# Second block: the first branch gate computed in three passes from split weights, and the query norm moved into the copies of the logits

## The chip, the core and the metric

The kernel runs as one program on one core of a Trainium2 chip. The metric is the device time of one execution in microseconds; the median of three executions before the change is 2667.74 us (2667.19 to 2668.96). The engines are named as in the profile: PE multiplies matrices, PEld is its weight load, DVE is the vector engine, ACT the scalar (activation) engine, POOL and SP issue transfers among other things.

## The reference, cut to what matters

Three transformer blocks run one after the other on 256 tokens of width 1024, all in float32. The change lies in the second block, after its first norm:

```python
xn = _rmsnorm(x, mix_norm[l])
h = xn @ w_in[l]
lru_x, lru_gate, q, k, v, qi, ki, wi, gate_a, gate_b = _split_cols(h)
ua = _causal_dwconv(lru_x, ...)
ya = _rg_lru(ua, ...)                      # a = exp(log_a); u = sqrt(-expm1(2 log_a)) * (i * ua); scan
ya = (ya * jax.nn.gelu(lru_gate)) @ w_lru_br[l]
qh = _rmsnorm(q.reshape(b, s, 8, 128), q_norm[l])     # per head
kh = _rmsnorm(k.reshape(b, s, 2, 128), k_norm[l])
yb = _dsa_attention(qh, kh, vh, qih, ki, wi * 8 ** -0.5, rel_bias) @ w_attn_br[l]
merged = sigmoid(gate_a) * ya + sigmoid(gate_b) * yb
x = x + merged @ w_out[l]
```

In the attention an indexer scores the keys (`qi`, `ki`, `wi`, relu), the best 64 of them are kept, and the logits `qh . kh * 128 ** -0.5` plus a bias go through a softmax. `gate_a` and `gate_b` are products with 1024 columns of `w_in` each.

## The kernel before, in words

Every engine runs its own instruction list, written out by hand in the order in which it stands in the source; semaphores connect them. A plan (`make_plan`) numbers the batches of products that PE makes, the four PSUM banks that they use in turn (kind W), the weight slabs and the slabs that are split. PE opens a bank only when its last user has copied it out (`open_bank` waits for `bank_copied`), and each batch adds one to `products_done`, for which the others wait (`filled`).

Weights come in slabs of 128 x 4096 floats (2 MB) through a ring of three slots; SP issues a slab as soon as PE has finished with the slot's last one. There are two ways to multiply with them. `feature_major` takes the slab as it is, in float32: the profile shows two records for each product of 128x128 with 128x256. `feature_major3` works with split numbers: ACT copies each half of the slab, rounded to fp32r, into a spare area (`high`, line 1855), DVE subtracts the copy from the slab and leaves the rest in the ring (`low`, line 2364), and PE adds three passes (high by high, high by low, low by high), one record each. Its `split_slab` waits for the first half's subtraction, and for the second half's when it comes to it.

In the stage of the change PE makes, in this order: the projections lru_x1, lru_gate, q, kv (three passes), the mean squares of q and k (`qk_ms`, line 1367: five products of `ones_mean` with the squares, which spread the mean over all partitions), qi (three passes), the LRU's two gates (`lru_ri`, line 1376), `kiwi` (line 1380, the indexer's key and weights), `gate_a` (line 1039, plain float32, 64 products in four batches), `wi` (line 1387), the first indexer products (line 1400) between those of `gate_b`, the logits (line 1420), lru_out (three passes), the product of the probabilities and values, and so on.

Beside it ACT runs the sigmoids of `lru_ri` (line 2011), Tanh (line 2022), the decay's Exp (line 2025, a table load ahead of it), three small copies from `kiwi` (lines 2029 and 2030), a Sqrt (line 2032), and then the sigmoids of `gate_a` (line 2036). These write into the area of the decay `l_a`, so the first one waits for the scan (`scan_done`). DVE normalises q and k (lines 2769 and 2770: reciprocal and product for four pieces of q and one of k), multiplies i by ua (line 2776), squares the decay (2778), forms 1 - a^2 with the Tanh (2780), multiplies by the Sqrt (2783) and scans (2785). So from Exp to the first sigmoid of `gate_a` there is one chain: Exp, 2778, 2780, Sqrt, 2783, scan, sigmoid. The bank of `wi` is that of the first batch of `gate_a`: PE's `wi` waits for that sigmoid.

After the last indexer products DVE selects the keys, and between its steps it makes the lru_out slabs' low parts; the logits' copies (line 2059) scale by 128 ** -0.5 on ACT. POOL loads the attention bias by three transfers (lines 2326 and 2330).

Of the kernel before, what the change touches and what calls it, by code (L numbers as in the profile page):

```python
# [31 lines left out]
T, D = 256, 1024  # L32
P = 128
# [186 lines left out]
def make_plan():  # L220
# [35 lines left out]
    p.add("qk_ms", "W" * 5)  # L256
# [3 lines left out]
    p.add("gate_a", "WWWW", [1, 3])  # L260
# [46 lines left out]
def network(nc, dram, out, const_at, col_at, row_at):  # L307
# [138 lines left out]
    bias2_last = AB[:, 2048:4096].rearrange("p (h s) -> p h s", h=8)  # L446
    bias_row = A[3][0:8, 1024:1536]
# [34 lines left out]
    def split_areas(name, s):  # L482

        t_ = {n: twins[n][:, :] for n in ("AB", "A3", "A4", "A5", "A6", "A8")}
        if name in ("lru_x1", "lru_gate", "q", "kv", "qi"):
            if (plan.split0[name] + s - plan.split0["lru_x1"]) % 2 == 0:
                return [(0, twins["AC"][:, 2048:4096]), (2048, t_["A4"])]
            return [(0, t_["A3"]), (2048, twins["xn"][:, :, :].rearrange("p t d -> p (t d)"))]
# [30 lines left out]
    root = [xn_flat[:, 512 * i:512 * i + 512] for i in range(4)] + [tmp[2]]  # L519
# [85 lines left out]
    def filled(eng, name, i, it=0):  # L605

        eng.wait_ge(products_done, plan.done(name, i) + it * len(plan.kinds[name]))
# [103 lines left out]
    def _(sp):  # L711
# [44 lines left out]
        def dense(name, w, n_slabs, c0=0):  # L756
            for s in range(n_slabs):
                load(name, s, two_halves(slot(name, s), k_rows(w, c0 + 512 * s, 512), 512))
# [115 lines left out]
        dense("gate_a", w_in2, 2, 4168)  # L874
# [63 lines left out]
    def _(pe):  # L938
        mm = nc.tensor.matmul

        def open_bank(name, i, it=0):

            w = plan.work(name, i)
            if w >= 4:
                pe.wait_ge(bank_copied[w % 4], w // 4 + it * (plan.kinds[name].count("W") // 4))
            return bank[4 + w % 4]
# [28 lines left out]
        def batch(ins):  # L975
            ins.then_inc(products_done, 1)
# [387 lines left out]
        for i in range(5):  # L1364
            b = open_bank("qk_ms", i)
            src = sq2[:, 2 * i:2 * i + 2, :].rearrange("p c t -> p (c t)") if i < 4 else sqk[:, :]
            batch(mm(b[:, :], ones_mean[:, :], src, start=True, stop=True))
# [14 lines left out]
        for s in range(2):  # L1382
            feature_major("gate_a", 2 * s, s, hT, DC)
# [30 lines left out]
        pe.wait_ge(S["qk_ready"], 5)  # L1414
# [393 lines left out]
    def _(act):  # L1808
# [195 lines left out]
        for i in range(5):  # L2004
            filled(act, "qk_ms", i)
            frees(run(root[i][:, :], work_bank("qk_ms", i)[:, :], ACT.Sqrt, bias=eps_col[:, 0:1]), "qk_ms", i)
# [16 lines left out]
        ins.then_inc(S["tanh_done"], 1)  # L2023
        for c in range(DC):
            ins = run(l_a[:, c, :], l_a[:, c, :], ACT.Exp, scale=nsp8[:, c:c + 1])
        ins.then_inc(S["decay_done"], 1)
        filled(act, "kiwi", 0)
# [11 lines left out]
        for i in range(8):  # L2039
            filled(act, *SCORE_AT[i])  # L2040
            if i >= 2:
                act.wait_ge(S["relu_used"], i - 1)
            else:
                filled(act, "qk_ms", 3)
            n = seen(i // 4)
            run(relu_s[i % 2][:, :, 0:n],
                bank_pair[i % 2][:, :].rearrange("p (d n) -> p d n", d=2)[:, :, 0:n], ACT.Relu, scale=64 ** -0.5)\
                .then_inc(S["relu_done"], 1)
        for i in range(4):
            if i == 2:  # L2050
                high("lru_out", 0)
            at = GATE_B_AT[i]
            filled(act, "gate_b", at)
            frees(run(l_i[:, 2 * i:2 * i + 2, :].rearrange("p g t -> p (g t)"), work_bank("gate_b", at)[:, :],
                      ACT.Sigmoid), "gate_b", at)
        for t in range(TT):
            for m in range(4):
                filled(act, "logits2", 4 * t + m)
                frees(run(att[t][:, 2 * m:2 * m + 2, 0:seen(t)],
                          work_bank("logits2", 4 * t + m)[:, :].rearrange("p (h s) -> p h s", h=2)[:, :, 0:seen(t)],  # L2060
                          ACT.Copy, scale=P ** -0.5), "logits2", 4 * t + m)
# [219 lines left out]
    def _(pool):  # L2281
# [42 lines left out]
        filled(pool, "qi", 1)  # L2324
        src = bass.AP(tensor=skew.tensor, offset=T - 1 - P, ap=[[8 * 512 - 1, P], [512, 8], [1, T]])
        pool.dma_start(bias2_last, src).then_inc(S["bias_in"], 16)
        pool.wait_ge(S["qk_ready"], 5)
# [18 lines left out]
    def _(dve):  # L2346
# [418 lines left out]
        for i in range(5):  # L2765
            a = (q2[:, 2 * i:2 * i + 2, :] if i < 4 else k2[:, :, :]).rearrange("p c t -> p (c t)")
            r = root[i]
            copied(dve, "qk_ms", i)
            link(v.reciprocal(r[:, :], r[:, :]))
            v.scalar_tensor_tensor(a, a, col("q_norm_2" if i < 4 else "k_norm_2"), r[:, :], ALU.mult, ALU.mult)\  # L2770
                .then_inc(S["qk_ready"], 1)
# [4 lines left out]
        link(v.tensor_tensor(l_i[:, :, :], l_i[:, :, :], l_ua[:, :, :], ALU.mult))  # L2776
        dve.wait_ge(S["decay_done"], 1)
        link(v.tensor_tensor(l_tmp[:, :, :], l_a[:, :, :], l_a[:, :, :], ALU.mult))
        dve.wait_ge(S["tanh_done"], 1)
# [9 lines left out]
        for i in range(4):  # L2789
            copied(dve, "lru_gate", i)  # L2790
        v.tensor_tensor(u_high[:, :, :], l_ua[:, :, :], l_g[:, :, :], ALU.mult)
# [512 lines left out]
```

## Time and profile before

| | |
|---|---|
| median of three executions | 2667.74 us |
| the profiled execution's own time | 2668.2 us |
| its span in the trace | 2666.4 us |
| PE busy | 2318.6 us, 87% |
| PEld busy | 1691.5 us, 63% |
| DVE busy | 1345.8 us, 50% |
| ACT busy | 809.5 us, 30% |
| HBM read | 717.68 MB, 270 GB/s over the span |

The shares are means over stages with different limits. Up to about 1171 us the kernel streams the experts' weights and the DMA engines are full; from there on the products follow each other nearly without a gap. What a change in one stage does is read from that stage: which engine works there without a pause, and which wait ends last.

### The profile page before, as it was taken

The page shows a single profiled execution, that of the slowest core. Times are in us where ns is not written, and L with a number is a line of the kernel's source. Part 1 is how long each engine was busy: PE and PEld are TensorE (multiplying, and loading weights), DVE is VectorE, ACT ScalarE, POOL GpSimd, SP SyncE. Part 2 cuts the span into 40 slices and gives each one's busy share as a digit, 9 for nine tenths or more (in the row PEclk, how much of TensorE's full clock was granted, in tenths as well). Part 3 has the DMA queues.
Part 4 walks back from the last instruction along what each step waited for, and adds up shares of the span by engine and source line. Part 5 has one row for each costly group of instructions (what it writes and reads, how often), then busy time and mean ns, then how long its engine had stood idle before and what let it go on. Part 6 is the DMA issues. An engine that isn't in the chain of part 4 may idle for free.

```text
span 2666.4 us, 34786 instructions
## 1 busy us (share of the span) xinstructions
PE 2318.6 (87%) x14408; PEld 1691.5 (63%) x14408; DVE 1345.8 (50%) x1898; ACT 809.5 (30%) x1141; POOL 23.0 (1%) x41
## 2 busy tenths in 40 slices
PE   6999776666667667689999999999999999999999
PEld 5997222121222212159898998888968888887887
DVE  5865100000000000036687776877687777777776
ACT  4342000000000000024454334434674334345433
POOL 1000000000000000000000000000000000000000
PEclk9999878778877787899999999999999999999999
DMA  9948999999999999985445555555505555552553
GB/s 387 353 167 356 407 429 429 428 429 428 429 429 428 428 429 429 428 347 182 172 146 167 186 189 174 189 189 174 190 1 189 190 177 186 189 179 81 183 189 127
DMA packets 219734, 720.23 MB, mean 270 GB/s; under 512 B 8312, under 2 KB 126088, under 8 KB 191600
## 3 DMA queue, kind: packets, MB, share of 16 engines
q1 hardware_dynamic: 217632, 708.87, 68.8%
q0 software_dynamic: 2000, 9.91, 1.0%
q8 instruction: 75, 1.23, 0.2%
q14 instruction: 27, 0.22, 0.0%
HBM read 717.68 MB, written 3.16 MB: 270 GB/s over the span
## 4 chain that ended last, share of the span: by engine, by line
PE 62%; DMA 32%; DVE 3%; SPq 1%; issue 1%; ACT 1%; POOLq 0%; POOL 0%; DVEq 0%; ACTq 0%
PE bank L1494 12%; DMA AB<-in_w_up_e 11%; DMA AB<-in_w_down_e 10%; DMA AB<-in_w_gate_e 9%; PE bank L968 6%; PE bank L969 6%; PE bank L970 6%; PE bank L1496 6%; PE bank_pair L968 5%; PE bank_pair L969 5%; PE bank_pair L970 5%; PE bank L1274 2%; PE bank L1039 2%; PE bank L1309 1%; DMA A<-in_w_ada 1%
## 5 line engine op out<-in xcount | busy, mean ns | idle before, releaser
L1496 PEld LDWEIGHTS bank<-HT_r,ring_r 128*128 128x128 f32 x1408 | 264.5, 188 | 62.0
L2663 DVE TENSOR_TENSOR A<-bank,A 128x512 f32<-128x512 f32 x16 | 11.1, 692 | 573.2 <-PE bank L1274 573.2
L1496 PE MATMUL bank<-HT_r,ring_r 128*128 128x256 f32 x1408 | 276.7, 278 | 0.0
L970 PE MATMUL bank<-HT_r,ring_r 128*128 128x256 f32 x904 | 256.4, 284 | 0.0
L2364 DVE TENSOR_TENSOR ring_r<-ring,AB_r 128x2048 fp32r<-128x2048 f32 (+1 forms) x81 | 179.9, 2261 | 53.9 <-ACT AB_r L1855 51.2
L1494 PE MATMUL bank<-HT_r,AB_r 128*128 128x512 f32 x640 | 201.9, 397 | 2.3 <-DVE HT_r L2372 2.3
L1494 PE MATMUL bank<-HT_r,AC_r 128*128 128x512 f32 x640 | 201.0, 395 | 0.0
L2364 DVE TENSOR_TENSOR ring_r<-ring,AC_r 128x2048 fp32r<-128x2048 f32 x66 | 148.5, 2289 | 76.9 <-ACT AC_r L1855 76.8
L2364 DVE TENSOR_TENSOR ring_r<-ring,A_r 128x2048 fp32r<-128x2048 f32 (+1 forms) x80 | 171.6, 2179 | 27.3 <-ACT A_r L1855 27.3
L1274 PE MATMUL bank<-ring,A 128*32 128x512 f32 x768 | 121.9, 764 | 72.3 <-DMA ring<-in_w_up_e 49.6
L2090 ACT ACTIVATE XB<-XB 128x256 f32<-128x256 f32 x112 | 46.8, 418 | 434.1 <-DVE XB L2933 318.4
L969 PE MATMUL bank_pair<-ring_r,XA_r 128*128 128x512 f32 x448 | 174.5, 389 | 0.0
L970 PEld LDWEIGHTS bank<-HT_r,ring_r 128*128 128x128 f32 x904 | 174.1, 193 | 0.0
L1855 ACT ACTIVATE AB_r<-ring 128x2048 fp32r<-128x2048 f32 (+1 forms) x79 | 144.9, 1882 | 59.5 <-PE bank L970 15.7
L970 PE MATMUL bank_pair<-A_r,XB_r 128*128 128x512 f32 x408 | 158.7, 389 | 0.0
L1954 ACT ACTIVATE A<-bank 128x512 f32<-128x512 f32 x16 | 9.6, 597 | 489.9 <-PE bank L1274 489.9
L2405 DVE TENSOR_REDUCE XB<-bank 128x256 f32<-128x512 f32 x176 | 120.9, 687 | 57.3 <-PE bank L1496 57.2
L1855 ACT ACTIVATE AC_r<-ring 128x2048 fp32r<-128x2048 f32 x66 | 123.2, 1916 | 87.5 <-DMA ring<-in_ffn_w_gu 76.3
L968 PE MATMUL bank_pair<-A_r,XA_r 128*128 128x512 f32 x384 | 149.6, 390 | 0.0
L1855 ACT ACTIVATE A_r<-ring 128x2048 fp32r<-128x2048 f32 (+1 forms) x80 | 142.2, 1816 | 12.9 <-DMA ring<-in_w_out 11.4
L1814 ACT ACTIVATE A<-bank 128x256 f32<-128x256 f32 (+2 forms) x56 | 22.9, 414 | 399.8 <-PE bank L1283 298.4
L968 PE MATMUL bank<-HT_r,AB_r 128*128 128x256 f32 x472 | 136.0, 288 | 3.5 <-DVE ring_r L2364 2.3
(579 smaller groups left out, 4690.9 us busy)
## 6 DMA issues: line engine op xcount, KB each, us to landing
ring<-in_ffn_w_gu SPq DMA_DIRECT2D x88, 1024.0 KB, 7.0
ring<-in_w_gate_e SPq DMA_DIRECT2D x24, 2048.0 KB, 35.6
ring<-in_w_up_e SPq DMA_DIRECT2D x24, 2048.0 KB, 32.4
ring<-in_w_in SPq DMA_DIRECT2D x46, 1024.0 KB, 9.7
ring<-in_w_down_e SPq DMA_DIRECT2D x23, 2048.0 KB, 35.7
ring<-in_ffn_w_down SPq DMA_DIRECT2D x40, 1024.0 KB, 6.6
ring<-in_w_up SPq DMA_DIRECT2D x24, 1024.0 KB, 6.6
A<-in_w_ada SPq DMA_DIRECT2D x17, 1024.0 KB, 11.7
```

The source lines that it names most:

```text
L968: mm(out_, lhs[0], rhs[0], start=start, stop=False, skip_group_check=True)
L969: mm(out_, lhs[0], rhs[1], start=False, stop=False, skip_group_check=True)
L970: return mm(out_, lhs[1], rhs[0], start=False, stop=stop, skip_group_check=True)
L1039: last = mm(b[:, f * T:(f + 1) * T], w[:, at:at + P], src[:, k, :], start=(k == 0), stop=(k == n_k - 1))
L1274: last = mm(b[32 * j:32 * j + 32, :], xe_now[:, k, :], w[:, col0:col0 + 512], start=(k == 0), stop=(k == DC - 1), tile_position=(0, 32 * j ...
L1309: last = mm(b[j:j + 32, :], e_hT[:, q * P + 32 * m:q * P + 32 * m + 32], w[:, w_q * D + 512 * half:w_q * D + 512 * half + 512], start=(m = ...
L1494: mm(both, high, h_both[:, :, k, :], start=(k == 0), stop=False, skip_group_check=True)
L1496: last = mm(both[:, 1, :], lows[k - k0], h_high[:, k, :], start=False, stop=(k == DC - 1), skip_group_check=True)
L1855: run(area[:, :], w[:, at:at + area.shape[1]], ACT.Copy).then_inc(S["high_ready"], 1)
L2090: run(f_act[b % 2], f_conv[b % 2], fn).then_inc(S["gelu_done"], 1)
L2364: v.tensor_tensor(twins[f"ring{slot}"][:, part], ring[slot][:, part], area[:, :].bitcast(fp32), ALU.subtract).then_inc(S["low_ready"], 1)
L2405: frees(v.tensor_reduce(dst, both, AX.X, ALU.add), name, i)
```

## The change

Five edits belong together.

- `gate_a` becomes a product in three passes. Its two slabs are loaded by feature halves (256 columns each), split by ACT and DVE into the areas `xn` and `A6`, and multiplied by the split input `h2`. Both slabs use the same two areas, so the copies of the second slab wait for the first slab's two batches.
- The mean squares of q are taken by token: 16 products of a 128x128 piece of the squares with one column of `ones_mean` into one bank of 16 columns, in place of four products of 128x512. `qk_ms` has two batches and no longer five.
- q is not normalised. The 16 columns' root, reciprocal and 128 ** -0.5 (`q_scale`) become the scale of the logits' copies, now one for each head and token tile; both gains are multiplied into k.
- The first logits' copy, the indexer's first two copies, POOL's first bias transfer and DVE's `u_high` wait for `gate_a`'s last batch or the new `qk_ready` counts, because areas are used longer.
- The numbers of waits follow.

```diff
-    p.add("qk_ms", "W" * 5)
+    p.add("qk_ms", "WW")
-    p.add("gate_a", "WWWW", [1, 3])
+    p.add("gate_a", "WWWW", [1, 3], split=2)
...
+        if name == "gate_a":
+            return [(0, twins["xn"][:, :, :].rearrange("p t d -> p (t d)")), (2048, t_["A6"])]
...
-        dense("gate_a", w_in2, 2, 4168)
+        for s in range(2):
+            dst = ring[slot("gate_a", s)][:, :].rearrange("p (a k n) -> p a k n", a=2, k=8)
+            load("gate_a", s, [(dst[:, a, :, :], k_rows(w_in2, 4168 + 512 * s + 256 * a, 256)) for a in range(2)])
... PE
-        for i in range(5):
-            b = open_bank("qk_ms", i)
-            src = sq2[:, 2 * i:2 * i + 2, :].rearrange("p c t -> p (c t)") if i < 4 else sqk[:, :]
-            batch(mm(b[:, :], ones_mean[:, :], src, start=True, stop=True))
+        b = open_bank("qk_ms", 0)
+        for t in range(TT):
+            for h in range(8):
+                last = mm(b[:, 8 * t + h:8 * t + h + 1], sq2[:, h, t * P:(t + 1) * P], ones_mean[:, 0:1],
+                          start=True, stop=True)
+        batch(last)
+        b = open_bank("qk_ms", 1)
+        batch(mm(b[:, :], ones_mean[:, :], sqk[:, :], start=True, stop=True))
...
-            feature_major("gate_a", 2 * s, s, hT, DC)
+            w = split_slab("gate_a", s)
+            for g in range(2):
+                b = open_bank("gate_a", 2 * s + g)
+                for f in range(2):
+                    for k in range(DC):
+                        last = mm3(b[:, f * T:(f + 1) * T], w(2048 * g + 256 * k + f * P, P), h2_parts(k),
+                                   k == 0, k == DC - 1)
+                batch(last)
... ACT
+        def gate_high(s, half):
+            w = loaded(act, "gate_a", s)
+            at, area = halves("gate_a", s)[half]
+            run(area[:, :], w[:, at:at + area.shape[1]], ACT.Copy).then_inc(S["high_ready"], 1)
+        gate_high(0, 0)
+        filled(act, "qk_ms", 0)
+        frees(run(q_scale, work_bank("qk_ms", 0)[:, 0:16], ACT.Sqrt, bias=eps_col[:, 0:1]), "qk_ms", 0)
+        filled(act, "qk_ms", 1)
+        frees(run(root_k[:, :], work_bank("qk_ms", 1)[:, :], ACT.Sqrt, bias=eps_col[:, 0:1]), "qk_ms", 1)
+        gate_high(0, 1)
...
         ins.then_inc(S["tanh_done"], 1)
+        filled(act, "gate_a", 0)
+        gate_high(1, 0)
         for c in range(DC):
             ins = run(l_a[:, c, :], l_a[:, c, :], ACT.Exp, scale=nsp8[:, c:c + 1])
         ins.then_inc(S["decay_done"], 1)
+        filled(act, "gate_a", 1)
+        gate_high(1, 1)
...
-                frees(run(att[t][:, 2 * m:2 * m + 2, 0:seen(t)],
...
+                for d in range(2):
+                    n = 8 * t + 2 * m + d
+                    ins = run(att[t][:, 2 * m + d, 0:seen(t)], work_bank("logits2", 4 * t + m)[:, d * T:d * T + seen(t)],
+                              ACT.Identity, scale=q_scale[:, n:n + 1])
+                frees(ins, "logits2", 4 * t + m)
... POOL
-        filled(pool, "qi", 1)
+        filled(pool, "gate_a", 3)
... DVE
+        low("gate_a", 0, which=(0,))
+        link(v.reciprocal(q_scale, q_scale))
+        low("gate_a", 0, which=(1,))
+        link(v.reciprocal(root_k[:, :], root_k[:, :]))
...
         link(v.tensor_tensor(l_i[:, :, :], l_i[:, :, :], l_ua[:, :, :], ALU.mult))
+        low("gate_a", 1, which=(0,))
         dve.wait_ge(S["decay_done"], 1)
         link(v.tensor_tensor(l_tmp[:, :, :], l_a[:, :, :], l_a[:, :, :], ALU.mult))
+        low("gate_a", 1, which=(1,))
         dve.wait_ge(S["tanh_done"], 1)
```

On ACT, around the decay. Before the change, from the last of the Tanh (XB<-AC) over the decay's Exp (AC<-AC), kiwi's copies (XB<-bank) and the Sqrt (XB<-XB) to the first sigmoid of `gate_a` (AC<-bank):

```order
L2022 ACTIVATE XB<-AC,small 128x256 x7
L2025 ACT_TABLE_LOAD
L2025 ACTIVATE AC<-AC,small 128x256 x8
L2029 ACTIVATE XB<-bank 64x256 [waits products_done]
L2029 ACTIVATE XB<-bank 64x256
L2030 ACTIVATE XB<-bank 8x256
L2032 ACT_TABLE_LOAD
L2032 ACTIVATE XB<-XB 128x2048 [waits mult_in]
L2036 ACT_TABLE_LOAD [waits products_done]
L2036 ACTIVATE AC<-bank 128x512 [waits scan_done]
```

After it, the same stretch; A_r and XA_r are the areas of the split copies:

```order
L2047 ACTIVATE XB<-AC,small 128x256 x7
L2024 ACTIVATE XA_r<-ring 128x2048 [waits slab_loaded2,products_done]
L2052 ACT_TABLE_LOAD
L2052 ACTIVATE AC<-AC,small 128x256 x8
L2024 ACTIVATE A_r<-ring 128x2048 [waits slab_loaded2,products_done]
L2058 ACTIVATE XB<-bank 64x256 [waits products_done]
L2058 ACTIVATE XB<-bank 64x256
L2059 ACTIVATE XB<-bank 8x256
L2061 ACT_TABLE_LOAD
L2061 ACTIVATE XB<-XB 128x2048 [waits mult_in]
L2065 ACT_TABLE_LOAD [waits products_done]
L2065 ACTIVATE AC<-bank 128x512 [waits scan_done]
```

The copy of the second slab's first half now stands between the Tanh and the Exp and waits for a batch of PE (`products_done`); the second half's stands behind the Exp.

On DVE, the same place: before, from k's normalisation (A<-A,cols,XB) over the product of i and ua (A<-A,AC) to the scan (AC<-AC,A).

```order
L2770 SCALAR_TENSOR_TENSOR A<-A,cols,XB 128x512 [waits dve_own]
L2776 TENSOR_TENSOR A<-A,AC 128x2048 [waits bank_copied1,bank_copied0,bank_copied2,bank_copied3,ua_ready]
L2778 TENSOR_TENSOR A<-AC 128x2048 [waits decay_done,dve_own]
L2780 SCALAR_TENSOR_TENSOR XB<-A,XB 128x2048 [waits tanh_done,dve_own]
L2783 TENSOR_TENSOR A<-A,XB 128x2048 [waits mult_out]
L2785 SCALAR_TENSOR_TENSOR AC<-AC,A 128x256 [waits dve_own]
```

After it; ring_r<-ring is a subtraction for a split slab, XA_r and A_r the areas:

```order
L2806 SCALAR_TENSOR_TENSOR A<-A,small,XB 128x512 [waits dve_own]
L2812 TENSOR_TENSOR A<-A,AC 128x2048 [waits bank_copied2,bank_copied1,bank_copied3,bank_copied0,ua_ready]
L2396 TENSOR_TENSOR ring_r<-ring,XA_r 128x2048 [waits high_ready,dve_own]
L2815 TENSOR_TENSOR A<-AC 128x2048 [waits decay_done]
L2396 TENSOR_TENSOR ring_r<-ring,A_r 128x2048 [waits high_ready,dve_own]
L2818 SCALAR_TENSOR_TENSOR XB<-A,XB 128x2048 [waits tanh_done]
L2821 TENSOR_TENSOR A<-A,XB 128x2048 [waits mult_out]
L2823 SCALAR_TENSOR_TENSOR AC<-AC,A 128x256 [waits dve_own]
```

Two subtractions have come in between, one ahead of the squared decay and one behind it.

On PE, behind the last product of kv. Before, the five mean squares (out<-moving operand, weights) and the first record of qi:

```order
L1367 MATMUL bank<-A,ones_mean 128x512 [waits bank_copied1,bank_copied2,bank_copied0,bank_copied3]
L1367 MATMUL bank<-A,ones_mean 128x512 [waits bank_copied1]
L1367 MATMUL bank<-A,ones_mean 128x512 [waits bank_copied2]
L1367 MATMUL bank<-A,ones_mean 128x512 [waits bank_copied3]
L1367 MATMUL bank<-XB,ones_mean 128x512 [waits bank_copied0]
L968 MATMUL bank<-AB_r,AC_r 128x256 [waits bank_copied1,low_ready]
```

After it:

```order
L1372 MATMUL bank<-ones_mean,A 128x1 [waits bank_copied1,bank_copied2,bank_copied0,bank_copied3]
L1372 MATMUL bank<-ones_mean,A 128x1 x15
L1376 MATMUL bank<-XB,ones_mean 128x512 [waits bank_copied1]
L973 MATMUL bank<-AB_r,AC_r 128x256 [waits bank_copied2,low_ready]
L974 MATMUL bank<-AB_r,AC_r 128x256
```

Sixteen products with one column stand where four with 512 stood; the squares are the weights now.

## Rows read from the trace of the kernel before

**Rows 1.** Windows, 1175 to 1350 us: busy us of each engine, granted clock, DMA

```profile
1175.00:1350.00 175.00, 174.97 (x1126) 159.64 (x1125) 120.46 (x166) 82.20 (x118) 5.16 (x7) 1.00 0.54 187
```

**Rows 2.** Timeline of PE: start us, length us, line, operation, count

```profile
1257.63 3.59 PE L1367 MATMUL bank<-A,ones_mean 128*128 128x512 f32 x8
...
1283.80 27.79 PE L1039 MATMUL bank<-HT,ring 128*128 128x256 f32 x128
1311.52 0.61 PE L1387 MATMUL bank<-consts,XB 8*128 8x8 f32 x4
```

**Rows 3.** Timeline of ACT, two stretches, idle before in brackets

```profile
1211.75 0.60 ACT L1990 ACTIVATE XA<-bank 128x512 f32<-128x512 f32 x1 [2.56 <-PE bank L970]
1217.51 0.60 ACT L1990 ACTIVATE XA<-bank 128x512 f32<-128x512 f32 x1 [1.56 <-PE bank L970]
...
1223.77 1.91 ACT L1855 ACTIVATE AC_r<-ring 128x2048 fp32r<-128x2048 f32 x1
...
1284.67 1.28 ACT L2025 ACT_TABLE_LOAD   x1
1285.97 3.30 ACT L2025 ACTIVATE AC<-AC,small 128x256 f32<-128x256 f32 x8
...
1294.02 1.91 ACT L2032 ACTIVATE XB<-XB 128x2048 f32<-128x2048 f32 x1 [2.41 <-DVE XB L2780]
...
1303.09 1.09 ACT L2036 ACTIVATE AC<-bank 128x512 f32<-128x512 f32 x2 [5.86 <-DVE AC L2785]
```

**Rows 4.** Timeline of DVE, two stretches

```profile
1225.71 2.29 DVE L2364 TENSOR_TENSOR ring_r<-ring,AC_r 128x2048 fp32r<-128x2048 f32 x1 [0.54 <-ACT AC_r L1855]
...
1260.46 3.35 DVE L2769 RECIPROCAL XA<-XA 128x512 f32<-128x512 f32 x1 [6.73 <-ACT XA L2006]
...
1289.37 2.29 DVE L2778 TENSOR_TENSOR A<-AC 128x2048 f32<-128x2048 f32 x1 [5.45 <-ACT AC L2025]
1291.70 2.29 DVE L2780 SCALAR_TENSOR_TENSOR XB<-A,XB 128x2048 f32<-128x2048 f32 x1
1295.96 2.29 DVE L2783 TENSOR_TENSOR A<-A,XB 128x2048 f32<-128x2048 f32 x1 [1.98 <-ACT XB L2032]
1298.29 4.77 DVE L2785 TENSOR_TENSOR_SCAN AC<-AC,A 128x256 f32<-128x256 f32 x8
```

**Rows 5.** Line 1113: min, median, max ns; first and last start

```profile
L1113 PE MATMUL bank<-ones,XB x32: 169/250/353, 29.5 to 33.7; 128*128 128x1 f32 x32
```

**Rows 6.** Windows while line 1113 runs, and right after the clock fell

```profile
29.40:31.40 2.00, 2.00 (x21) 2.00 (x20) 0.79 (x2) 1.66 (x1) 0.00 (x0) 1.00 1.05 387
32.00:38.80 6.80, 6.64 (x19) 4.54 (x19) 3.01 (x6) 4.31 (x7) 6.41 (x10) 0.50 1.06 403
```

**Rows 7.** Timeline of PE: two waits in the third block

```profile
1938.55 0.61 PE L1707 MATMUL bank<-consts,A 128*15 128x128 f32 x4 [2.68 <-DVE A L3150]
...
2430.88 0.33 PE L1430 MATMUL bank<-consts,AC 128*128 128x128 f32 x1 [2.34 <-DVE AC L3055]
```

**Rows 8.** Windows around those two waits: granted clock third from the end

```profile
1937.00:1950.00 13.00, 11.45 (x72) 6.67 (x72) 9.30 (x24) 8.15 (x34) 0.00 (x0) 0.74 0.00 0
2429.00:2439.00 10.00, 7.82 (x56) 4.99 (x57) 7.73 (x24) 5.83 (x24) 0.00 (x0) 0.83 0.32 103
```

**Rows 9.** Timeline of ACT, the logits' copies

```profile
1344.49 1.67 ACT L2059 ACTIVATE A<-bank 128x256 f32<-128x256 f32 x4
...
1349.23 0.60 ACT L2059 ACTIVATE XA<-bank 128x512 f32<-128x512 f32 x1 [0.27 <-PE bank L1420]
```

**Rows 10.** Timeline of DVE, first use of those copies

```profile
1352.42 2.28 DVE L2840 TENSOR_TENSOR XA<-XA,AB 128x2048 f32<-128x2048 f32 x1
```

**Rows 11.** Timeline of PE, second slab of the LRU's output product

```profile
1361.60 0.39 PE L968 MATMUL bank<-AB_r,HT_r 128*128 128x256 f32 x1 [0.90 <-DVE ring_r L2364]
```

**Rows 12.** DMA issues, 1180 to 1360 us: KB each, us to landing

```profile
ring<-in_w_in SPq DMA_DIRECT2D x18, 1024.0 KB, 7.4
...
AB<-bias_rows POOLq DMA_DIRECT2D x1, 1024.0 KB, 10.9
```

More of the change, by code:

```diff
@@ L446, in network @@
     bias2_last = AB[:, 2048:4096].rearrange("p (h s) -> p h s", h=8)
+    q_scale, gain_qk = narrow(16), narrow(1)
     bias_row = A[3][0:8, 1024:1536]
@@ L518, in network @@
     xn_flat = xn[:, :, :].rearrange("p t d -> p (t d)")
-    root = [xn_flat[:, 512 * i:512 * i + 512] for i in range(4)] + [tmp[2]]
+    root_k = tmp[2]
     w_o_areas = [AB if len(split_areas(f"w_o{h}", 0)) == 1 else XA for h in range(2)]
@@ L1413, in _ @@
         feature_major("gate_b", 0, 1, hT, DC, batches=GATE_B_AT[2:4])
-        pe.wait_ge(S["qk_ready"], 5)
+        pe.wait_ge(S["qk_ready"], 2)
         for t in range(TT):
@@ L2002, in _ @@
         copy_out("kv", 1, v2[:, :, :].rearrange("p t n -> p (t n)"))
-        for i in range(5):
-            filled(act, "qk_ms", i)
-            frees(run(root[i][:, :], work_bank("qk_ms", i)[:, :], ACT.Sqrt, bias=eps_col[:, 0:1]), "qk_ms", i)
+        def gate_high(s, half):
[8 more added lines that the diff above has]
+        gate_high(0, 1)
         def ri(i):
@@ L2043, in _ @@
             else:
-                filled(act, "qk_ms", 3)
+                filled(act, "gate_a", 3)
             n = seen(i // 4)
@@ L2055, in _ @@
                       ACT.Sigmoid), "gate_b", at)
+        act.wait_ge(S["qk_ready"], 1)
         for t in range(TT):
@@ L2058, in _ @@
                 filled(act, "logits2", 4 * t + m)
-                frees(run(att[t][:, 2 * m:2 * m + 2, 0:seen(t)],
-                          work_bank("logits2", 4 * t + m)[:, :].rearrange("p (h s) -> p h s", h=2)[:, :, 0:seen(t)],
-                          ACT.Copy, scale=P ** -0.5), "logits2", 4 * t + m)
+                for d in range(2):
[3 more added lines that the diff above has]
+                frees(ins, "logits2", 4 * t + m)
         high("lru_out", 1)
@@ L2323, in _ @@
         pool.wait_ge(S["rows_out"], 32)
-        filled(pool, "qi", 1)
+        filled(pool, "gate_a", 3)
         src = bass.AP(tensor=skew.tensor, offset=T - 1 - P, ap=[[8 * 512 - 1, P], [512, 8], [1, T]])
         pool.dma_start(bias2_last, src).then_inc(S["bias_in"], 16)
-        pool.wait_ge(S["qk_ready"], 5)
+        pool.wait_ge(S["qk_ready"], 2)
         for i in range(2):
@@ L2764, in _ @@
         low("qi", 0)
[L2765 to L2771, printed above, removed]
+        low("gate_a", 0, which=(0,))
+        copied(dve, "qk_ms", 0)
+        link(v.reciprocal(q_scale, q_scale))
+        v.tensor_scalar(q_scale, q_scale, P ** -0.5, None, ALU.mult).then_inc(S["qk_ready"], 1)
+        v.tensor_tensor(gain_qk, col("q_norm_2"), col("k_norm_2"), ALU.mult)
+        copied(dve, "qk_ms", 1)
+        low("gate_a", 0, which=(1,))
+        link(v.reciprocal(root_k[:, :], root_k[:, :]))
+        k_flat = k2[:, :, :].rearrange("p c t -> p (c t)")
+        v.scalar_tensor_tensor(k_flat, k_flat, gain_qk, root_k[:, :], ALU.mult, ALU.mult)\
+            .then_inc(S["qk_ready"], 1)
         dve.wait_ge(S["ua_ready"], 1)
@@ L2790, in _ @@
             copied(dve, "lru_gate", i)
+        filled(dve, "gate_a", 3)
         v.tensor_tensor(u_high[:, :, :], l_ua[:, :, :], l_g[:, :, :], ALU.mult)
```

## The prediction, written before the change was run

> **What bounds the kernel now.** I read the table of slices first: up to about 1171 us the DMA engines are full, and the change touches nothing there. Then the windows of the stage that holds the change. From 1175 to 1350 us PE is busy for 174.97 of 175.00 us at a granted clock of 1.00, while DVE works 120 and ACT 82 us [rows 1]. So PE's own list sets the end here: a microsecond taken off it counts if no wait takes its place, and a microsecond freed on DVE or ACT counts for nothing by itself. Last the timelines of PE, ACT and DVE: which pieces the change shortens, and what PE's next step waits for. A little later PE waits 0.90 us for DVE [rows 11]; that chain starts from the indexer's products on PE, so it moves with PE and takes no part of the sum.
>
> **The change, part by part.**
>
> *gate_a in three passes.* Plain, it runs from 1283.80 to the start of wi at 1311.52, 27.72 us for four batches [rows 2]. A batch of 48 three-pass records takes 5.76 us: the copies of two such batches of lru_gate start 5.76 us apart [rows 3], so four take 23.04. By PE's work alone the gain is 4.7 us.
>
> *Mean squares of q.* Four products of 128x512 go, eight records in 3.59 us [rows 2], some 3.5 without the last one's tail. Sixteen with one column come, 32 records. Their nearest row is a product of the same shape at the kernel's start, line 1113 [rows 5]: 21 records in 2.00 us while the clock was at 1.00 [rows 6], 0.095 us each, so 3.0 us and a gain of 0.5. The bounds: at line 1113's whole rate (first to last start 4.2 us for 31, the clock fallen on the way) 4.3 us, a loss of 0.8; a gain above 0.5 would need a record under 0.095, for which the nearest row gives no reason, and I allow 1.0. The page TensorE: Matmul & The Clock Gate of the Trainium skill (section LDWEIGHTS) gives a weight load as its columns over 1.2 GHz, 107 ns for 128, whatever the moving operand. By that the 32 records take an estimated 3.4 us and the edit is worth 0.1 and not 0.5; this trace has 0.095 us, and I go by it.
>
> *The new order on ACT and DVE, the step on which the forecast rests.* Before, Exp follows Tanh at once, at 1285.97 [rows 3], 2 us after gate_a has begun. Now the copy for the second slab's first half stands ahead of Exp on ACT and waits for gate_a's first batch, since it overwrites that batch's area. Behind it are queued the table load, Exp, and so the whole chain to the sigmoid of gate_a, for which PE's wi waits (it takes that batch's bank). From gate_a's start the new chain is:
> first batch done and seen, 5.76 + 0.25 = 6.0; copy 1.9; table load 1.3 (1284.67 to 1285.97); Exp until DVE starts 3.4 (1285.97 to 1289.37); squared decay 2.3; the new subtraction 2.3 (the length of such a step); next step until Sqrt 2.3 (1291.70 to 1294.02); Sqrt until DVE 1.9 (to 1295.96); product 2.3 (to 1298.29); scan until the sigmoid 4.8 (to 1303.09); sigmoid and hand-over 0.7 [rows 3, 4]. Sum 29.2 us. The second copy (Exp's end + 1.9) is ready before the new subtraction starts, within 0.5 us, so it adds nothing.
> Before, wi started 27.72 us after gate_a began, with the scan long done (the sigmoid at 1303.09). Now gate_a's products end after 23.1 us and wi starts after 29.2: the gain turns into an idle stretch of 6.1 us and wi is 1.5 us later, against the 0.5 gained by the mean squares. Together +1.0 us. Since the chain starts from PE, anything that delays PE ahead of gate_a passes through whole. Both ends: if the subtraction overlaps its neighbours as closely as such steps can, +0.6; if a hand-over more is late, +1.6.
>
> *The clock after the idle stretch.* In the third block PE waited 2.68 and 2.34 us [rows 7], and both times the granted clock went to the lower level (1.2 GHz): a mean of 0.74 over 13 us is 6.8 us at half rate, 0.83 over 10 us is 3.4 us [rows 8]. A stretch of 6.1 us is longer than both. The plain products of gate_b that follow are paced by columns, so each low microsecond costs half: 1.7 us for 3.4, 3.4 us for 6.8. A part of the low time may pass while PE still idles; I take 1.4. The lower bound is 0. The same page (its table Why this matters for your kernels) says that a pause of PE puts the clock back to half rate; the trace agrees twice.
>
> *The clock during the one-column products.* Line 1113 kept PE busy in name, and the clock fell from 1.00 to 0.50 at 32.0, 2.5 us after it began, and stayed down for 6.8 us [rows 5, 6]. The new products are the same kind for 3 us, with dense work on both sides. If it falls, the rest of them and the start of qi run at half rate; a three-pass record has 256 columns, 0.21 us at 1.2 GHz against 0.12 (5.76 / 48), so 3.4 us low cost 1.5. I take 1.5 as the likelier; the bounds are 0 and 3.0.
>
> *What is hidden.* Four reciprocals and products on DVE go (3.35 us each for the first [rows 4]); DVE had room then, and PE waits for none of it. ACT's first two copies and DVE's subtractions for the first slab: the slab is issued when kv's products end, at 1257.63 [rows 2], and lands in about 7.4 us [rows 12], at 1265; two copies of 1.9, a table load of 1.3 and a subtraction of 2.3 later [rows 3, 4] it is split at about 1273, some 10 us before gate_a begins. If that cover were gone, PE would wait at gate_a's start. The second slab's first half is subtracted by +10.3 us, needed at +11.5. The logits' copies become 16: two of 128x128 in place of one of 0.42 us [rows 9], two of 128x256, at most 0.84, in place of one of 128x512 with 0.60 [rows 3]. The last bank, copied at 1349.83 before [rows 9], is then copied under 0.3 us later; DVE takes the second tile's from 1352.42 on [rows 10]. POOL's bias transfer starts only with gate_a's last batch, 23 us into it, and lands in 10.9 us [rows 12]; with as much again for the two behind it that is 45 us after gate_a's start, while DVE adds it at 1352.42 [rows 10], 68 us after.
>
> *Sum.* +1.0 + 1.4 + 1.5 = +3.9 us. The profiled execution took 2668.2 us, 1.8 more than its span, and lies 0.5 above the median; the difference goes onto the median: 2667.74 + 3.9 = 2671.6 us.
>
> **Rivals.**
> - *Only one of the two clock falls comes.* For it: the falls need not come at every low stretch, and dense work surrounds the new products. Against: both have their pattern in the rows. +2.5 us, 2670.2.
> - *The clock does not fall at all.* +1.0 us, 2668.7. Against it stand both waits of rows 7.
> - *The chain does not bind, and PE's work alone decides.* Then 4.7 + 0.5 go, -5.2 us, 2662.5. For it: every other wait in the stage is covered. Against: on ACT the copy with its wait stands ahead of Exp, and 29.2 is far from 23.1.
> - *Slower: the low clock lasts long.* One mechanism: a restart into light products (wi and the indexer's, 128x8 and 64 rows) keeps the clock down for the long 6.8 us both times. Then 1.0 + 3.4 + 3.0 = +7.4 us, 2675.1. It decides once the two low stretches together exceed some 9 us. For it: two of the three falls above lasted 6.8. Against: dense work follows after two microseconds at most here.
>
> **How the numbers follow.** No change means within 0.2%, 5.3 us, about what a measurement can tell apart here. Both falls, short: 0.46, its own range 2669.8 to 2673.2. One fall 0.22, none 0.07, chain not binding 0.06, long low clock 0.19. The range reaches from no fall with the smaller chain (2668.0) to most of the long case (2674.6). Faster: most of the non-binding case just misses the bound, 0.04. Slower: the long case and the upper edge of the forecast, 0.21. The rest, 0.75, is within.
>
> **What would show it.** The chain: Exp starting about 9 us after gate_a's first product and not 2; one idle stretch of PE of about 6 us ahead of wi, ended by ACT's sigmoid; gate_a's records 0.12 us apart for 23 us. The clock: 0.50 in the windows behind that stretch, and from the one-column products on into qi. Wrong would be the forecast if wi starts without a wait, if the scan ends before gate_a's last batch, or if PE stops at the start of gate_a or between its slabs.

## The result, and the profile after

The changed kernel takes 2671.18 us (median of 18 executions, 2666.19 to 2677.23), the kernel before in the same series 2667.68 (18 executions, 2662.71 to 2669.54). The ratio is 1.0017, 95% interval 1.0011 to 1.0023: 3.5 us more where 3.9 were forecast, inside the bound of 0.2% and inside the range. The profiled execution took 2673.77 us with a span of 2672.0. Of all executions reported here two stand apart from the rest, 2743.88 and 7590.14 us in the run first_spread_b; its ratio leaves them out, and nothing here explains them.

Between 1255 and 1352 us PE waited for nothing before; now its waits there hold one row, and it is PE's longest from 1171 us to the end:

```profile
PE bank L1403 <- ACT AC L2065: 5.9, 1, 5.9
```

Line 1403 is wi, line 2065 the sigmoid of gate_a on ACT. PE's timeline has the same wait in its place (start, length, line, operation, idle before in brackets); the rows answer to [rows 2]:

```profile
1260.11 3.63 PE L1372 MATMUL bank<-ones_mean,A 128*128 128x1 f32 x32
1263.60 1.10 PE L1376 MATMUL bank<-XB,ones_mean 128*128 128x512 f32 x2
...
1315.60 0.98 PE L1403 MATMUL bank<-consts,XB 8*128 8x8 f32 x4 [5.92 <-ACT AC L2065]
1316.51 1.22 PE L1416 MATMUL bank_pair<-XB,A 64*128 64x128 f32 x8
...
1349.98 2.38 PE L1436 MATMUL bank<-A,HT 128*128 128x128 f32 x18
...
1367.80 0.39 PE L973 MATMUL bank<-AB_r,HT_r 128*128 128x256 f32 x1 [0.91 <-DVE ring_r L2396]
```

The chain that ends this wait runs over ACT and DVE. First ACT, to be read beside [rows 3]: the copy of line 2024 at 1292.36 waited 5.08 us for gate_a's first batch, and the table load and Exp (line 2052) stand behind it:

```profile
1283.89 3.39 ACT L2047 ACTIVATE XB<-AC,small 128x256 f32<-128x256 f32 x8
1292.36 1.91 ACT L2024 ACTIVATE XA_r<-ring 128x2048 fp32r<-128x2048 f32 x1 [5.08 <-PE bank L975]
1294.29 1.28 ACT L2052 ACT_TABLE_LOAD   x1
1295.59 3.31 ACT L2052 ACTIVATE AC<-AC,small 128x256 f32<-128x256 f32 x8
...
1305.79 1.92 ACT L2061 ACTIVATE XB<-XB 128x2048 f32<-128x2048 f32 x1 [2.73 <-DVE XB L2818]
...
1314.86 2.06 ACT L2065 ACTIVATE AC<-bank 128x512 f32<-128x512 f32 x4 [5.86 <-DVE AC L2823]
```

And DVE, beside [rows 4]; line 2396 at 1301.26 is the new subtraction inside the chain:

```profile
1298.93 2.29 DVE L2815 TENSOR_TENSOR A<-AC 128x2048 f32<-128x2048 f32 x1 [2.26 <-ACT AC L2052]
1301.26 2.29 DVE L2396 TENSOR_TENSOR ring_r<-ring,A_r 128x2048 fp32r<-128x2048 f32 x1
1303.47 2.28 DVE L2818 SCALAR_TENSOR_TENSOR XB<-A,XB 128x2048 f32<-128x2048 f32 x1
1307.73 2.29 DVE L2821 TENSOR_TENSOR A<-A,XB 128x2048 f32<-128x2048 f32 x1 [1.98 <-ACT XB L2061]
1310.06 4.76 DVE L2823 TENSOR_TENSOR_SCAN AC<-AC,A 128x256 f32<-128x256 f32 x8
```

From gate_a's first product (1286.22) to wi (1315.60) that is 29.38 us. PE's own part of it is over after some 23.4: its last record of gate_a starts at 1309.40 and ends at 1309.68. In the windows below (busy us of PE, PEld, DVE, ACT and POOL with their counts, then granted clock, DMA share, GB/s) PE then stands still, and the clock goes to the lower level while it does.

```profile
1286.22:1309.40 23.18, 23.18 (x193) 23.13 (x192) 11.06 (x6) 14.88 (x20) 0.00 (x0) 1.00 0.44 158
1309.50:1313.20 3.70, 0.18 (x2) 0.00 (x0) 3.67 (x7) 0.00 (x0) 2.95 (x4) 1.00 0.53 167
1313.30:1315.50 2.20, 0.00 (x0) 0.00 (x0) 2.17 (x4) 0.64 (x2) 0.46 (x1) 0.51 1.03 397
```

```profile
1260.20:1263.50 3.30, 3.30 (x33) 3.30 (x31) 0.00 (x0) 0.60 (x1) 0.00 (x0) 1.00 0.60 170
1263.70:1269.60 5.90, 5.90 (x46) 5.42 (x46) 0.00 (x0) 1.04 (x1) 0.00 (x0) 1.00 0.76 247
...
1315.70:1320.00 4.30, 4.30 (x18) 3.60 (x19) 4.26 (x3) 2.07 (x6) 0.00 (x0) 0.50 1.05 372
1320.00:1350.00 30.00, 30.00 (x149) 25.11 (x148) 22.14 (x58) 8.11 (x11) 0.00 (x0) 1.00 0.33 117
```

In this second group wi and gate_b's first products run at 0.50 (the lower of the two levels, 1.2 GHz) up to about 1320, while the one-column products and qi behind them (1260 to 1270) kept 1.00. So one of the two forecast falls came in this execution, and the other did not.

The stage is easiest to compare in three parts, each between two starts on PE: mean squares to gate_a, gate_a to wi, wi to the logits.

| | mean squares to gate_a | gate_a to wi | wi to logits | sum |
|---|---|---|---|---|
| before | 26.17 | 27.72 | 32.27 | 86.16 |
| after | 26.11 | 29.38 | 34.38 | 89.87 |

From the logits to the wait for the output product's second slab it is 17.82 us after (1349.98 to 1367.80) and 17.81 before (1343.79 in the trace of before, to 1361.60 [rows 11]): the norm in the logits' copies costs PE nothing there. The whole span grew by 5.6: 3.7 in the stage, 2.5 ahead of it (it starts at 1260.11 and not 1257.63), in the experts, where DMA moves 428 GB/s and sets the pace, and 0.6 less behind the start of the logits (1322.0 against 1322.6). In the traces of this study the stage starts between 1256.7 and 1260.7, whatever the kernel.

### The profile page after: what moved, and what is told of

It reads as the page before. It is cut to its first block, busy times and chain, and to the rows that moved or that the text cites. A ratio compares the mean times of both kernels' runs of the same rounds, so it can differ in the third digit from the quotient of the medians.

```text
span 2672.0 us, 34955 instructions
## 1 busy us (share of the span) xinstructions
PE 2315.5 (87%) x14496; PEld 1692.3 (63%) x14496; DVE 1338.9 (50%) x1897; ACT 816.3 (31%) x1150; POOL 23.0 (1%) x41
## 4 chain that ended last, share of the span: by engine, by line
PE 62%; DMA 31%; DVE 4%; ACT 1%; SPq 1%; issue 1%; POOLq 0%; POOL 0%; DVEq 0%; ACTq 0%
PE bank L1510 12%; DMA AB<-in_w_up_e 11%; DMA AB<-in_w_gate_e 10%; DMA AB<-in_w_down_e 9%; PE bank L973 6%; PE bank L975 6%; PE bank L974 6%; PE bank L1512 6%; PE bank_pair L973 5%; PE bank_pair L975 5%; PE bank_pair L974 5%; PE bank L1279 2%; PE bank L1314 1%; DMA A<-in_w_ada 1%; PE bank L1044 1%
```

## The experiments

The theory was: (1) the chain through ACT decides when wi starts; (2) the idle stretch before wi lets the clock fall; (3) sixteen one-column products in a row let it fall too, in some executions. The rivals were that PE's own work or the later norm costs the time, that something other than the clock slows the work behind wi, and that a one-column product counts as a pause wherever it stands. The experiments ran in three series, each with the kernel before beside it. All starts from here on are read from the PE timelines as above.

**The changed kernel once more** (no edit). 

> The changed kernel unaltered, a second trace and the reference of this series. Both theories: about 3.5 us over the kernel before, PE idle for 5.9 us ahead of wi, wi 29.4 us after gate_a's first product. What is open is the clock: the theory of the idle stretch expects it low right behind that stretch again (for 3.4 or 6.8 us); whether it also falls during the one-column products is a toss-up, and a second trace says more.

Measured: 2672.27 us (11 executions) against 2667.65, ratio 1.0018 [1.0007, 1.0029]. This time both falls came. Windows over the one-column products' second half and qi's start, and behind wi:

```profile
1260.20:1266.40 6.20, 6.20 (x24) 5.17 (x24) 0.00 (x0) 0.97 (x1) 0.00 (x0) 0.50 0.79 259
...
1315.70:1321.20 5.50, 5.50 (x20) 4.57 (x21) 5.46 (x3) 2.06 (x6) 0.00 (x0) 0.50 1.04 354
```

The parts are 29.26, 29.38 and 34.97, sum 93.61. The chain is the same to 0.01 us; what differs in the stage between these two executions is the clock, 3.15 us in the first part alone.

**Exp ahead of the copies.** On ACT Exp goes before the wait for gate_a's first batch, and the second slab's second copy behind kiwi's; DVE's order follows.

```
-        filled(act, "gate_a", 0)
-        gate_high(1, 0)
         for c in range(DC):
             ins = run(l_a[:, c, :], l_a[:, c, :], ACT.Exp, scale=nsp8[:, c:c + 1])
         ins.then_inc(S["decay_done"], 1)
-        filled(act, "gate_a", 1)
-        gate_high(1, 1)
+        filled(act, "gate_a", 0)
+        gate_high(1, 0)
...
+        filled(act, "gate_a", 1)
+        gate_high(1, 1)
```

> The changed kernel with one thing moved: the copies of gate_a's second slab stand behind the decay's Exp (and their subtractions later on DVE), so the chain to the sigmoid no longer waits for gate_a's first batch. Theory (the chain through ACT's order, and the clock after the idle stretch): Exp starts 2 us after gate_a's first product and not 9, wi starts about 24.5 us after it and not 29.4, PE idles under 2 us there, the clock stays at 1.00; 7 us less than the changed kernel, about 2664.5, 3 us below the kernel before. Rival (the query norm's new form costs the time: thin products, logits' copies): the order of the copies matters little, 2670 to 2672.

Measured: 2667.18 us (12) against 2667.65, ratio 0.9995 [0.9986, 1.0003]. ACT's timeline shows Exp right behind Tanh and the copy behind Exp:

```profile
1282.68 3.39 ACT L2047 ACTIVATE XB<-AC,small 128x256 f32<-128x256 f32 x8
1286.08 1.28 ACT L2050 ACT_TABLE_LOAD   x1
1287.38 3.31 ACT L2050 ACTIVATE AC<-AC,small 128x256 f32<-128x256 f32 x8
1291.15 1.92 ACT L2024 ACTIVATE XA_r<-ring 128x2048 fp32r<-128x2048 f32 x1 [0.46 <-PE bank L975]
...
1296.91 1.91 ACT L2024 ACTIVATE A_r<-ring 128x2048 fp32r<-128x2048 f32 x1 [2.81 <-PE bank L975]
...
1300.13 1.92 ACT L2061 ACTIVATE XB<-XB 128x2048 f32<-128x2048 f32 x1
...
1309.21 2.07 ACT L2065 ACTIVATE AC<-bank 128x512 f32<-128x512 f32 x4 [5.86 <-DVE AC L2823]
```

wi starts 24.94 us after gate_a (1285.01 to 1309.95) and not 29.38: part (1) of the theory holds, by 4.4 us. But the median stayed 2.7 us above what was expected. The parts say where: 27.75, 24.94 and 33.94, sum 86.63, with the clock at 0.50 twice, once behind the one-column products and once behind a wait of only 1.56 us ahead of wi:

```profile
1260.60:1263.60 3.00, 3.00 (x9) 1.97 (x9) 0.00 (x0) 0.00 (x0) 0.00 (x0) 0.50 1.10 363
...
1311.90:1315.00 3.10, 3.10 (x9) 2.43 (x8) 3.07 (x2) 0.00 (x1) 0.56 (x2) 0.50 1.07 407
```

The expectation had the clock at 1.00 all through. What is left of the wait has the same form as the first mistake: the second copy (1296.91) waits 2.81 us for gate_a's second batch, and the Sqrt (1300.13) stands behind it on ACT, though DVE's step for it ended at 1297.67. Moving that copy behind the Sqrt was not tried.

**The idle stretch filled.** Thirteen unused dense products ahead of wi.

```
         copied(pe, "kiwi", 0)
+        for i in range(13):
+            mm(bank[3][:, 0:T], ident, hT[:, i % DC, :], start=True, stop=True)
         b = open_bank("wi", 0)
```

> The changed kernel with 13 extra float32 products of 128x128 with 128x256 (about 5.6 us, results unused, into a bank that the indexer overwrites) behind gate_a, in the stretch in which PE idles. It separates the wait from the clock. Theory: wi still starts 29.4 us after gate_a's first product, but the clock stays at 1.00 and gate_b's first quarter runs at full rate: 2.1 us less than the changed kernel, about 2669. If the wait alone were the cost: no difference; if filling only adds work: later by up to 1 us.

Measured: 2668.30 us (11), ratio 1.0003 [0.9994, 1.0012], 4.0 us below the unaltered kernel of the same series where 2.1 was expected. Windows over the filled stretch and from wi to the logits:

```profile
1307.90:1314.00 6.10, 5.89 (x29) 4.86 (x27) 6.03 (x10) 0.72 (x2) 3.50 (x5) 1.00 0.72 239
1314.00:1346.00 32.00, 32.00 (x164) 26.86 (x165) 26.34 (x59) 10.20 (x17) 0.00 (x0) 1.00 0.47 165
```

The parts are 27.73, 29.29 and 32.27; the first has the fall at the one-column products. PE does the same work from wi to the logits, wi starts only 0.1 us earlier, and with the clock at 1.00 that part takes what it took before, to 0.01 us. So the 2.1 to 2.7 us behind wi are the clock's, and its fall comes from PE standing still (one trace with the stretch filled, against the two above without): part (2) holds, and the rival that something else slows that work falls.

**The norm alone.** gate_a as before, in one pass; only the later norm with its one-column products is left of the change.

```
-    p.add("gate_a", "WWWW", [1, 3], split=2)
+    p.add("gate_a", "WWWW", [1, 3])
...
-            w = split_slab("gate_a", s)
...
+            feature_major("gate_a", 2 * s, s, hT, DC)
```

> The kernel before with the query norm's new form alone (mean squares by token, scale in the logits' copies, both gains on k); gate_a plain as before, no split slabs. Theory: within 1 us of the kernel before (the 32 thin records last as long as the eight they replace, 0.1 us less), up to 1.5 us more in executions in which the clock falls behind them. Rival (the norm's form costs the time): 3 to 4 us over the kernel before, as the whole change.

Measured: 2668.86 us (11), ratio 1.0005 [0.9996, 1.0013]. The parts are 29.48, 27.72 and 32.28, sum 89.48: the second and third as before, the first 3.3 us longer, with the clock at 0.50 behind the one-column products:

```profile
1256.80:1259.00 2.20, 2.20 (x23) 2.20 (x21) 0.00 (x0) 1.88 (x2) 0.00 (x0) 1.00 0.39 66
1260.00:1266.00 6.00, 6.00 (x23) 4.97 (x24) 2.44 (x4) 0.96 (x2) 0.00 (x0) 0.50 0.69 262
1267.00:1313.00 46.00, 46.00 (x248) 40.90 (x247) 21.88 (x17) 23.34 (x45) 3.50 (x5) 1.00 0.55 192
```

The expectation had up to 1.5 us for such a fall. The median moved by 1.2 us and not by 3.3, which the interval does not tell from nothing.

**One-column products spread.** They stand two by two behind the three-pass products of qi's first accumulation instead of in a row ahead of qi:

```
+                for k in range(DC):
+                    last = mm3(b[:, f * T:(f + 1) * T], w(k * 512 + (2 * g + f) * P, P), h2_parts(k),
+                               k == 0, k == DC - 1)
+                    if (g, f) == (0, 0):
+                        for t in range(TT):
+                            thin = mm(ms[:, 8 * t + k:8 * t + k + 1], sq2[:, k, t * P:(t + 1) * P],
+                                      ones_mean[:, 0:1], start=True, stop=True)
```

Three kernels got this edit in one series: the changed one, the one with the norm alone, and the one with Exp ahead.

> The changed kernel with nothing left out, but its sixteen one-column products stand two by two between the three-pass products of qi's first accumulation instead of in a row ahead of qi. Theory (products of one moving column in a row let the clock fall, dense ones between them hold it): no stretch at 0.50 around them, 26.1 us from the first of them to gate_a's first product as in the profile of the changed kernel without that fall (29.3 in its second profile), 29.4 to wi as there, since the chain behind gate_a is not touched, and the fall behind wi's idle stretch stays (34.4): 89.9 us in the stage, and a median 2 us below the unaltered one, about 2670. Rival (each one-column product counts as a pause wherever it stands): a fall in the middle of qi, 27.7 to 29.5 us to gate_a, median 2671 to 2673.

> The norm in the logits' copies alone, gate_a as before in one pass (as in the run norm_only), with the one-column products spread among qi's. Theory (norm_only's 3.3 us in the stage were the clock's fall at these products and nothing else): no stretch at 0.50, 26.1, 27.7 and 32.3 us, 86.1 in the stage, median as before, 2667.7 within 0.7. Rival (the later norm costs by itself, in the logits' copies or in what follows): 1 us or more above before without any fall of the clock in the stage.

> Exp ahead of gate_a's copies (as in the run exp_first) and the one-column products spread among qi's (as in the run spread). Theory: 26.1 us to gate_a, 24.9 to wi, then 32.3 if the 1.6 us idle stretch ahead of wi doesn't let the clock fall, 34 if it does as in exp_first: 83.3 to 85, against 86.2 before, so 2664.8 to 2666.5. Rival (each one-column product counts wherever it stands): 27.7 to 29.3 us to gate_a, 2666.5 to 2669.

Measured, with the first part of the spread kernels counted from qi's first product. The left column is from the series above (before: 2667.65), the right one from this series, on another chip (before: 2667.45):

| kernel | in a row: median, parts | spread: median, parts |
|---|---|---|
| changed | 2672.27; 29.26, 29.38, 34.97 | 2671.64; 26.09, 29.37, 34.81 |
| norm alone | 2668.86; 29.48, 27.72, 32.28 | 2667.14; 26.28, 27.72, 32.28 |
| Exp ahead | 2667.18; 27.75, 24.94, 33.94 | 2663.62; 26.09, 24.94, 32.25 |

The ratios of the spread kernels to before are 1.0014 [1.0005, 1.0023], 0.9999 [0.9990, 1.0008] and 0.9985 [0.9976, 0.9994]. The changed kernel's median is 1.6 us above what was expected, though its stage is 0.4 above. In all three traces the clock stays at 1.00 around the one-column products. For the one with the norm alone (first row) and the one with Exp ahead (second group), up to the logits:

```profile
1250.00:1313.00 63.00, 63.00 (x383) 57.01 (x382) 29.81 (x22) 29.73 (x53) 3.51 (x5) 1.00 0.55 188
1313.00:1345.00 32.00, 32.00 (x164) 26.82 (x164) 20.23 (x56) 9.49 (x15) 0.00 (x0) 1.00 0.37 132
```

```profile
1250.00:1307.60 57.60, 56.15 (x427) 53.47 (x426) 30.83 (x24) 33.60 (x55) 0.88 (x1) 1.00 0.46 149
1308.00:1345.00 37.00, 37.00 (x195) 31.45 (x195) 30.90 (x76) 14.67 (x32) 2.22 (x4) 1.00 0.60 214
```

So it is the row of them that lets the clock fall, not the single product: the rival of part (3) falls. In norm_only's pair the later norm costs 0.1 us in the stage beyond that (86.28 against 86.16). With Exp ahead not only the first fall went but also the one behind wi, although PE's wait there is the same 1.56 us (line 1411 is wi in this kernel):

```profile
1307.71 0.58 PE L1411 MATMUL bank<-consts,XB 8*128 8x8 f32 x4 [1.56 <-ACT AC L2073]
1308.22 0.71 PE L1424 MATMUL bank_pair<-XB,A 64*128 64x128 f32 x8
...
1339.96 5.40 PE L1444 MATMUL bank<-A,HT 128*128 128x128 f32 x32
```

**All three together**: Exp ahead, the products spread, and four unused dense products in what is left of the idle stretch (the edits above).

> The run first_spread with four unused dense products (their result is read by nobody) in the idle stretch ahead of wi, 4 x 0.46 us from the run filled. Theory: 26.1 us to gate_a, 24.9 to 25.4 to wi, 32.3 to the logits as before, no stretch at 0.50 from 1250 to 1350: 83.3 to 83.8 us against 86.2 before, 2664.8 to 2665.3, ratio 0.999, faster than both kernels. Rival (the time from wi on is set by something else than the clock): 34 us there, 2666.5.

Measured: 2664.38 us (11), ratio 0.9993 [0.9984, 1.0002]; parts 26.09, 25.04 and 32.28. The stage is as expected, but there was nothing left for the four products to hold up, and the version without them is as good or better.

**Two pairs in one series.** The spread changed kernel had come out only 0.6 us below the unaltered one of another series, so the unaltered one and the spread one ran side by side, and likewise the two with Exp ahead.

> The changed kernel unaltered, beside the run spread_b in one series. Theory (the one-column products in a row let the clock fall in most executions): a stretch at 0.50 behind them in the trace or, if this execution is one without, 26.1 us from the first of them to gate_a; median 2671 to 2672.5. Rival: as spread_b within 0.5 us.

> The run spread once more, in one series with the unaltered kernel, since its median (2671.6) was only 0.6 us below the run again, of another series. Theory: no stretch at 0.50 from 1250 to 1310, and 1 to 2.5 us below again_b. Rival (what the spread products save is lost elsewhere, or the fall is rarer in the timed executions than in the traces): within 0.5 us of again_b.

> The run exp_first once more, in one series with first_spread_b, which differs from it by the place of the one-column products alone. Theory: a stretch at 0.50 behind the one-column products, most often also behind wi, and a median 2 to 4 us above first_spread_b (3.6 over two series). Rival: within 1 us of it.

> The run first_spread once more: whether it is faster than both kernels. Theory: no stretch at 0.50 from 1250 to 1340, 83.3 us in the stage against 86.2 before, median 2.9 to 3.8 us below before (ratio 0.9985 to 0.9990), interval below 1. Rival (its first median was a lucky draw): ratio 0.9995 or above.

Measured against 2666.75 before: unaltered 2668.59 (ratio 1.0016 [1.0006, 1.0027]), spread 2671.72 (1.0020 [1.0011, 1.0028]); Exp ahead 2668.06 (1.0003 [0.9994, 1.0012]), and spread as well 2664.43 (0.9989 [0.9980, 0.9998]). The second pair repeats: 3.6 us apart again, the parts 27.73, 24.94 and 33.94 against 26.09, 24.94 and 32.25, that is 3.3 us in the stage. The last one is 2.3 us below before, where 2.9 to 3.8 was expected; its interval lies below 1, as expected.

The first pair is a miss: the spread kernel's median lies 3.1 us above the unaltered one's, where 1 to 2.5 below was expected, and the unaltered one's lies 2.4 below the lower end of its own expectation (2671). Spreading did not make the changed kernel faster. Over all their series the unaltered kernel's 40 executions (18, 11 and 11) have a mean of 2671.3 us, the spread kernel's 22 one of 2671.3. Two things in the traces bear on it. The unaltered kernel's three traces have the fall at the one-column products only once (after and again_b run the first part in 26.11), so spreading had less to give than the 2 us expected. And two of the three (again and again_b) lack the falls of the clock at about 1675 and 2436 us that both traces of the spread kernel have. From the logits to the end they take 1318.1 us, after and both spread ones 1322.0. The windows around 2436 us of the unaltered kernel's run again and of the spread kernel (PE busy, granted clock, DMA share):

```profile
2420.00:2450.00 30.00, 25.85 (x222) 1.00 0.22 71
```

```profile
2420.00:2450.00 30.00, 27.30 (x207) 0.94 0.27 91
```

The two kernels have the same instructions there. What decides whether those later falls come is left open; it was not tried. What these executions do have is a narrower scatter: 14 of the unaltered kernel's 40 are under 2669 us, and 10 are above 2674.71, the slowest of the spread kernel's 22, of which three are under 2669.

## Why the prediction was right

*The chain decides wi's start: right, term by term.* From gate_a's start in the trace of after, with the forecast behind each: first batch seen 6.14 (6.0), copy 1.93 (1.9), table load 1.30 (1.3), Exp until DVE starts 3.34 (3.4), squared decay 2.33 (2.3), subtraction 2.21 (2.3), next step until Sqrt 2.32 (2.3), Sqrt 1.94 (1.9), product 2.33 (2.3), scan 4.80 (4.8), sigmoid and hand-over 0.74 (0.7): 29.38 against 29.2. Exp starts 9.4 us after gate_a's first product, and PE stands still for 5.92 us and not 6.1. Exp moved ahead takes 4.4 us off this stretch, so the cause is shown and not only read. What gate_a's products save on PE is all idle time; it is 4.4 us and not 4.7, by the trace of filled, where the next product follows 23.30 us after gate_a's first.

*Mean squares: mis-sized.* The sum gave them a gain of 0.5 us from 0.095 us a record at line 1113 [rows 5, 6]. In a row at full clock they took 3.49 us (1260.11 to 1263.60), 0.109 each, and the part up to gate_a came out 0.06 shorter. The row was misread: the 21 records that its window counts take in three of line 990 and those that reach over its ends. In the trace of before 22 records of line 1113 start from 29.52 to 31.87, 0.112 us apart, as the new ones do. The estimate that the forecast set aside, from the weight load in TensorE: Matmul & The Clock Gate of the Trainium skill (section LDWEIGHTS), had 107 ns a record and a gain of 0.1; both traces agree with it. With the chain's 0.2 that makes +1.6 us where the sum had +1.0.

*The clock behind the idle stretch: right, and too small.* The fall came in all five traces with a wait of 5.92 us. The forecast had 1.4; it cost 2.1 (after, 34.38 against 32.27), 2.7 (again), 2.0 (again_b, 34.28), 2.5 and 2.5 (the two spread ones, 34.81 and 34.76). The mis-sized term is the length: the low stretch was the long kind each time, 6.83 us, where the forecast counted 3.4 and the three falls seen before had been 6.8, 6.8 and 3.4 us long [rows 6, 8]. Of it 1.1 to 2.5 us passed while PE still stood; of the rest about half was lost (in after 2.1 of 4.6), as forecast.

*The clock at the one-column products: right in kind, not in every execution.* The forecast took 1.5 us as if it always came. With the products in a row it came in five of seven traces, 2.4 to 3.4 us after the first of them, at a cost of 1.6 us (short low stretch: exp_first, exp_first_b and filled) or 3.2 (long: again, and norm_only against its spread version); of the changed kernel unaltered in one of three. Spread, in none of six. PE's list up to the row's end is the same in the seven; what decides whether the fall comes was not tried.

*The sum: near in part by luck.* +1.6 and +2.1 make the +3.7 us of the stage in after, with the one fall; again_b, with the same one, has +3.6; again, with both, has +7.45, the forecast's rival of the long low clock (+7.4). The case that the forecast held likeliest, both falls and both short, is in none of the three. Its +3.9 is near because three errors cancel in after: +0.6 for the mean squares and the chain, +0.7 for a dearer fall behind wi, -1.5 for one at the one-column products that did not come. The changed kernel's executions lie over 11 to 14 us in a series and those before over 7 to 9; its traces differ from each other in these falls, in the later ones named above and in the experts, and in nothing else that I found.

*What was called hidden was hidden.* PE waits neither at gate_a's start nor between its slabs. The first slab landed 8.5 us after kv's products ended (1268.56, forecast 7.4), which the 10 us of cover took. The second slab's first half was subtracted 10.45 us after gate_a began (forecast 10.3, needed at 11.5).

The version with Exp ahead of the copies and the one-column products spread beats both kernels by a little: 2663.62 and 2664.43 us in two series, 3.8 and 2.3 below before, ratios 0.9985 and 0.9989, both intervals below 1; in the second series it is 4.2 below the changed kernel.

## What to carry to other kernels

When an in-order engine gets a new instruction that waits for a later piece of work, add up the whole chain queued behind it: here a copy of 1.9 us placed one position too early turned the 4.4 us saved on PE into idle time, and moving it behind Exp took 4.4 us off the stretch up to wi. Idle time on PE was paid twice here, once as the wait of 5.9 us and once as 2.0 to 2.7 us of low clock afterwards. One-column products in a row often had the same fall and never had it between dense ones; the changed kernel as a whole was no faster for spreading them, the one with Exp ahead was, by 3.6 us. When falls of the clock come in some executions only, compare stages in several traces before trusting a difference of medians.

## What the runs showed of the hardware

- One-column products in a row kept PE busy in every window, yet the granted clock went from 1.00 to 0.50 in the later part of the row, 2.4 to 3.4 us after it began, in five of seven traces; with the same products between dense ones it stayed at 1.00 in all six.
- A wait of 1.56 us ahead of wi was followed by a fall in both traces that had one 50 us earlier (exp_first, exp_first_b), and by none in both that had not (first_spread, first_spread_b). The instructions from there on are the same. Since the earlier fall also makes the wait come some 1.6 us later in the stage, the four traces do not tell a memory of the fall from a matter of when the wait comes; why is open.
- The low stretches came in two lengths, about 3.4 and about 6.8 us, at the same place of the same program in different executions: behind the one-column products at the kernel's start ([rows 5] has them in the kernel before) it is 6.83 us in first_spread and 3.41 in first_spread_b.
